# Sample-state outer products of layer 0 from stacked (head, token) rows on four TensorE row groups

## The edit

Once per mixer ScalarE gathers the sample columns of the four heads' keys and values (`gathered`, 8 blocks of 32 columns), TensorE transposes them in two steps, and ScalarE copies the result to `stacked`, whose 128 rows are (head, token). One GpSimd product makes `vbs` for all heads. The prompt's states are multiplied on their own, and the sample states in two halves of four sequences: in each, one 32-row matmul for each head, at rows 32h to 32h + 31, into a bank of its own. VectorE updates half by half; the mLSTM decay is applied ahead of that (`m_decay`), partly ahead of the 1/std. The mLSTM weights reach a column of (head, token) by two DMAs and a VectorE product (`wls`). Four warming matmuls (`warm(4, 3)`) follow the first mLSTM half, and the order of the output units' banks changes.

```diff
+            def stack_heads(p, bank):
+                pe.wait_ge(*at(p + "gath", 1))
+                for part in range(2):
+                    last = tr(PS[:, bank, 128 * part:128 * part + 128], gathered[:, 4 * part:4 * part + 4, :].rearrange("p a b -> p (a b)"), 128)
+                last.then_inc(s(p + "stack_pe"), 1)
+            def prompt_state(p, bank):
+                for h in range(H):
+                    c = slice(128 * h, 128 * h + 128)
+                    for i in range(2):
+                        mm(PS[:, bank, c], ktok[:, i, c], vd[:, i, h, :], start=i == 0, stop=False)
+                    last = mm(PS[:, bank, c], ktok[0:R2, 2, c], tail[0:R2, h, :], start=False, stop=True)
+                last.then_inc(s(p + "state_pe"), 1)
+            def sample_states(p, half, banks):
+                for h in range(H):
+                    r = slice(TS * h, TS * h + TS)
+                    last = mm(PS[:, banks[h], :], stacked[r, 0, :], vbs[r, 4 * half:4 * half + 4, :].rearrange("p a b -> p (a b)"),
                               start=True, stop=True)
                 last.then_inc(s(p + "state_pe"), 1)
...
             head_vars("r_")
+            pe.wait_ge(*at("m_att", 4))
+            stack_heads("r_", 5)
             unit0(25)
             pe.wait_ge(*at("r_vd", 1))
-            pe.wait_ge(*at("m_att", 4))
-            r_state(0, [at("r_rstd", 1)])
+            pe.wait_ge(*at("r_rstd", 1))
+            prompt_state("r_", 0)
             unit0(26)
-            r_state(1, [])
+            pe.wait_ge(*at("r_vb", 1))
+            sample_states("r_", 0, RBANKS)
             unit0(27)
-            r_state(2, [at("r_stu", 1)])
+            pe.wait_ge(*at("r_stu", 4))
+            sample_states("r_", 1, RBANKS)
             unit0(28)
-            r_state(3, [at("r_stu", 2)])
...
             partial(34, carried("m_o", stB, 3, 1))
+            pe.wait_ge(*at("m_oev", 3))
+            stack_heads("m_", 4)
             partial(35, None)
...
-            m_state(0, [at("half_ev", 8)])
-            m_state(1, [at("m_rstd", 1)])
+            prompt_state("m_", 5)
+            pe.wait_ge(*at("half_ev", 8))
+            pe.wait_ge(*at("m_stack", 1))
+            pe.wait_ge(*at("m_vb", 1))
+            pe.wait_ge(*at("m_rstd", 1))
+            sample_states("m_", 0, MBANKS)
+            warm(4, 3)
...
                 if n == 36:
-                    m_state(2, [at("m_stu", 1)])
-                if n == 37:
-                    m_state(3, [at("m_stu", 2)])
+                    pe.wait_ge(*at("m_stu", 4))
+                    sample_states("m_", 1, MBANKS)
...
                 if n == 24:
+                    A(gathered, P[:, 4:12, TP:T], COPY).then_inc(s("r_gath"), 1)
                     act.wait_ge(*at("r_cent", 1))
                     A(xT[:, 4:8, :], xT[:, 0:4, :], SQR).then_inc(s("r_sq"), 1)
                 if n == 25:
+                    unstack("r_", 5)
                     tables()
                     act.wait_ge(*at("r_var", 1))
...
+            m_decay(0)
+            m_decay(1)
             unit0_lo(38)
+            m_decay(2)
             dve.wait_ge(*at("m_rstd", 1))
...
+            m_decay(3)
             x_lo("out", 1, mix, 4)
             m_update(0)
-            m_update(1)
...
-            m_update(2)
             unit0_lo(39)
-            m_update(3)
+            m_update(1)
```

More of the change, by code:

```diff
@@ L41 @@
           mask=(4 * T + 4 * ATT, ATT), gq=(4 * T + 5 * ATT, 128),
-          gk=(128 + 4 * T + 5 * ATT, 8), gk2=(136 + 4 * T + 5 * ATT, 36), blk=(172 + 4 * T + 5 * ATT, 9))
+          gk=(128 + 4 * T + 5 * ATT, 8), gk2=(136 + 4 * T + 5 * ATT, 36), blk=(172 + 4 * T + 5 * ATT, 9),
+          gks=(181 + 4 * T + 5 * ATT, 8), blks=(189 + 4 * T + 5 * ATT, 8))
 C1 = dict(incl=(0, T), strict=(T, T), same8=(2 * T, T), eye=(3 * T, T), gla=(4 * T, T), rst=(5 * T, T),
           seg9=(6 * T, SEGS * R2), blk=(6 * T + SEGS * R2, 9), tri=(6 * T + SEGS * R2 + 9, 64))
-N0, N1 = 181 + 4 * T + 5 * ATT, 6 * T + SEGS * R2 + 73
+N0, N1 = 197 + 4 * T + 5 * ATT, 6 * T + SEGS * R2 + 73
 C4 = dict(rst0=(0, T), rneg=(T, T), rstg=(2 * T, T))
@@ L282, in build @@
         ROW = [dring[0:4, N4 + 344 * i:N4 + 344 * (i + 1)] for i in range(8)]
-        vb = [carve(dring, 4480, 1152, SEGS, 128), carve(dring, 0, 1152, SEGS, 128)]
+        gathered = carve(dring, 768, 256, 8, 32)
+        stacked, tail, vbs = carve(dring, 0, 256, 2, 128), carve(dring, 256, 512, 4, 128), carve(dring, 4480, 1024, NB, 128)
+        wcol, wls = carve(arena, 9108, 1), carve(arena, 9112, 8)
         mixf, zf = mix[:].rearrange("p a b -> p (a b)"), zT[:].rearrange("p a b -> p (a b)")
@@ L419, in build @@
         o_rows = nc.dram_tensor("o_rows", [LAST, D], F32, kind="Internal").ap()
+        wrow = nc.dram_tensor("weight_row", [4, 32], F32, kind="Internal").ap()
         rowd = nc.dram_tensor("row_copies", [4, 4, 344], F32, kind="Internal").ap()
@@ L435, in build @@
         GPAIRS = [(4, 7), (5, 7), (0, 1), (2, 3)]
-        RPAIRS = [(4, 5), (1, 2), (4, 5), (1, 2)]
-        MPAIRS = [(4, 7), (0, 1), (4, 7), (0, 1)]
+        RBANKS, MBANKS = (1, 2, 4, 5), (4, 7, 0, 1)
         LCHUNK = [(1, 2, 3), (4, 5, 6)]
@@ L554, in _ @@
             sp.wait_ge(*at("m_out", 1))
-            sp.wait_ge(*at("m_state_pe", 4))
+            sp.wait_ge(*at("m_state_pe", 3))
             over_halves(ffn_half)
@@ L804, in r_out @@
                 out_mm(bank, values(h), h, "later")
[L806 to L810, removed]
             def m_scores(h, bank, free):
@@ L824, in m_out @@
                 out_mm(num, values(h), h, "later")
[L826 to L830, removed]
             pe.wait_ge(*at("xlo", 2))
@@ L890, in _ @@
             head_vars("r_")
+            pe.wait_ge(*at("m_att", 4))
+            stack_heads("r_", 5)
             unit0(25)
             pe.wait_ge(*at("r_vd", 1))
-            pe.wait_ge(*at("m_att", 4))
-            r_state(0, [at("r_rstd", 1)])
+            pe.wait_ge(*at("r_rstd", 1))
+            prompt_state("r_", 0)
             unit0(26)
-            r_state(1, [])
+            pe.wait_ge(*at("r_vb", 1))
+            sample_states("r_", 0, RBANKS)
             unit0(27)
-            r_state(2, [at("r_stu", 1)])
+            pe.wait_ge(*at("r_stu", 4))
+            sample_states("r_", 1, RBANKS)
             unit0(28)
-            r_state(3, [at("r_stu", 2)])
             m_tokens(0, 3, at("r_rstd", 1))
             unit0(29)
-            m_tokens(1, 4, at("r_stu", 3))
-            m_tokens(2, 5, at("r_stu", 3))
+            m_tokens(1, 4, at("r_stu", 7))
+            m_tokens(2, 5, at("r_stu", 8))
             m_tokens(3, 3, at("m_tok", 1))
@@ L910, in _ @@
             pe.wait_ge(*at("ld_stB", 16))
-            m_out(0, 1, 2, at("r_stu", 4))
+            m_out(0, 1, 2, at("r_stu", 8))
             unit0(31, carried("m_o", stB, 0, 1))
@@ L936, in _ @@
             pe.wait_ge(*at("m_vd", 1))
-            m_state(0, [at("half_ev", 8)])
-            m_state(1, [at("m_rstd", 1)])
-            OBANK = [2, 3, 6, 4, 7, 0, 1, 5]
-            OFREE = [at("m_rstd", 1), at("m_rstd", 1), at("m_nst", 1), at("m_stu", 3), at("m_stu", 3), at("m_stu", 4), at("m_stu", 4), at("m_pst", 1)]
+            prompt_state("m_", 5)
[5 more added lines that the diff above has]
+            warm(4, 3)
+            OBANK = [2, 3, 6, 5, 4, 7, 0, 1]
+            OFREE = [at("m_rstd", 1), at("m_rstd", 1), at("m_nst", 1), at("m_pst", 1), at("m_stu", 5), at("m_stu", 6), at("m_stu", 7), at("m_stu", 8)]
             pe.wait_ge(*at("xlo", 4))
@@ L1397, in m_tok, with unstack @@
                 A(dst[0:n, i, :], PS[0:n, bank, :], COPY).then_inc(s("m_tok"), 1)
+            def unstack(p, bank):
+                act.wait_ge(*at(p + "stack_pe", 1))
+                A(stacked, PS[:, bank, 0:256].rearrange("p (a b) -> p a b", a=2), COPY).then_inc(s(p + "stack"), 1)
             for c in range(2):
@@ L1434, in _ @@
                 if n == 29:
-                    act.wait_ge(*at("r_state_pe", 4))
+                    act.wait_ge(*at("r_state_pe", 1))
                     A(pst[:], PS[:, 0, :].rearrange("p (a b) -> p a b", a=4), COPY).then_inc(s("r_pst"), 1)
@@ L1443, in _ @@
                 if n == 31:
+                    A(gathered, P[:, 20:28, TP:T], COPY).then_inc(s("m_gath"), 1)
                     m_tok(4, 4)
@@ L1463, in _ @@
             unit0_hi(37)
+            unstack("m_", 4)
             act.wait_ge(*at("m_oev", 4))
             norm("m_", lambda: unit0_hi(38))
+            act.wait_ge(*at("m_state_pe", 1))
+            act.wait_ge(*at("st_rp", 16))
+            A(pst[:], PS[:, 5, :].rearrange("p (a b) -> p a b", a=4), COPY).then_inc(s("m_pst"), 1)
             x_hi("out", 1, mix, at("m_out", 1))
             unit0_hi(39)
-            act.wait_ge(*at("m_state_pe", 4))
-            act.wait_ge(*at("st_rp", 16))
-            A(pst[:], PS[:, 5, :].rearrange("p (a b) -> p a b", a=4), COPY).then_inc(s("m_pst"), 1)
             def layer_norm(p, scaled, where=None, gain=None, squared=lambda: None):
```

(59 more changed lines are left out.)

## The computation

```python
def _retention_step(S, inp, log_gamma):
    q, k, v = inp
    ...
    k_dec = k * jnp.exp((c - 1.0 - t[None, :]) * log_gamma[:, None])[:, :, None]
    S = jnp.exp(c * log_gamma)[:, None, None] * S + jnp.einsum('bhsd,bhse->bhde', k_dec, v)
    return S, o

def _mlstm_step(carry, inp):
    ...
    w_last = jnp.exp(b[..., -1:] - b + it - m_new[..., None])
    decay = jnp.exp(b[..., -1] + m - m_new)
    C = decay[..., None, None] * C + jnp.einsum('bhs,bhsd,bhse->bhde', w_last, k, v)
    n = decay[..., None] * n + jnp.einsum('bhs,bhsd->bhd', w_last, k)
    return (C, n, m_new), h
```

## Baseline

| What | Value |
| --- | --- |
| time, median of 3 runs | 1475.88 us (1474.56 to 1477.16) |
| profiled execution, its own time | 1474.52 us |
| its span in the profile | 1472.7 us |
| TensorE (PE) busy | 1390.2 us, 94% of the span |
| VectorE (DVE) busy | 1002.9 us, 68% |
| ScalarE (ACT) busy | 721.6 us, 49% |
| GpSimd (POOL) busy | 262.1 us, 18% |
| chain of work that ended last | PE 77%, DVE 11%, DMA 5%, ACT 4%, issue 3% |

### Its profile

One profiled execution on the slowest core, in us unless ns is written; L12 is line 12 of the kernel. 1 busy time (PEld: TensorE's weight loads), 2 busy tenths in 40 slices (PEclk: granted clock), 3 DMA queues, 4 the chain that ended last, 5 costly groups with the idle time before them and its releaser, 6 DMA issues.

```text
span 1472.7 us, 18505 instructions
## 1 busy us (share of the span) xinstructions
PE 1390.2 (94%) x7966; PEld 1194.6 (81%) x7966; DVE 1002.9 (68%) x931; ACT 721.6 (49%) x603; POOL 262.1 (18%) x179
## 2 busy tenths in 40 slices
PE   7999998999999989999998897999999999999994
PEld 6998876899999788997568475888888888888882
DVE  4834476554454569653865755888888888888886
ACT  3524322432332486321221435776777677777771
POOL 0401312000000021001420030000000004267761
PEclk9999998999999999999798988999999999999997
DMA  6623635645524052212336176999999993400003
GB/s 247 227 98 98 217 100 158 199 123 190 160 87 150 10 166 97 77 44 58 90 120 223 49 285 246 365 395 373 386 365 389 385 385 122 171 15 15 15 15 101
DMA packets 81930, 258.31 MB, mean 175 GB/s; under 512 B 11840, under 2 KB 48020, under 8 KB 69048
## 3 DMA queue, kind: packets, MB, share of 16 engines
q1 hardware_dynamic: 66008, 224.46, 42.0%
q0 software_dynamic: 15840, 32.67, 7.2%
HBM read 309.56 MB, written 16.72 MB: 222 GB/s over the span
## 4 chain that ended last, share of the span: by engine, by line
PE 77%; DVE 11%; DMA 5%; ACT 4%; issue 3%; POOL 0%; POOLq 0%; SPq 0%; DVEq 0%; ACTq 0%
PE PS L611 11%; PE PS L613 10%; PE PS L612 10%; PE PS L1272 7%; PE PS L1270 7%; PE PS L1275 7%; DMA u_raw<-in_w_moe 3%; PE PS L1293 3%; PE PS L1297 3%; PE PS L1294 3%; PE PS L596 3%; PE PS L982 2%; ACT u_hi L1678 1%; PE PS L729 1%; PE PS L735 1%
## 5 line engine op out<-in xcount | busy, mean ns | idle before, releaser
L2563 DVE TENSOR_TENSOR u_lo<-u_raw,u_hi 128x2816 fp32r<-128x2816 f32 x144 | 443.0, 3090 | 104.3 <-ACT u_hi L1678 103.6
L1678 ACT ACTIVATE u_hi<-u_raw 128x2816 fp32r<-128x2816 f32 x144 | 368.2, 2562 | 161.2 <-DMA u_raw<-in_w_moe 111.9
L611 PE MATMUL PS<-x_in_hi,p_hi 128*128 128x304 f32 x480 | 155.8, 324 | 13.7 <-DVE x_in_lo L1953 10.6
L613 PE MATMUL PS<-x_in_hi,p_lo 128*128 128x304 f32 x480 | 147.1, 307 | 0.0
L612 PE MATMUL PS<-x_in_lo,p_hi 128*128 128x304 f32 x480 | 146.8, 306 | 0.0
L1270 PE MATMUL PS<-u_hi,xg_hi 128*128 128x512 f32 x576 | 140.5, 376 | 4.9 <-DVE xg_lo L2645 2.5
L1272 PE MATMUL PS<-u_hi,xg_lo 128*128 128x512 f32 x576 | 141.4, 377 | 0.0
L1275 PE MATMUL PS<-u_lo,xg_hi 128*128 128x512 f32 x576 | 140.3, 375 | 0.0
L1899 POOL DMA_INDIRECT u_raw<-in_w_moe,wpick x48 | 122.2, 2546 | 92.9 <-PE PS L1275 65.6
L611 PE MATMUL PS<-x_out_hi,w_parts 128*128 128x304 f32 x416 | 127.9, 307 | 6.6 <-DVE x_out_lo L1953 6.6
L613 PE MATMUL PS<-x_out_hi,w_parts 128*128 128x304 f32 x416 | 126.9, 305 | 0.0
(11 more groups left out here) (525 smaller groups left out, 2481.8 us busy)
## 6 DMA issues: line engine op xcount, KB each, us to landing
u_raw<-in_w_moe SPq DMA_DIRECT2D x96, 1408.0 KB, 8.4
p_raw<-in_w_first SPq DMA_DIRECT2D x40, 512.0 KB, 3.6
p_raw<-in_w_second SPq DMA_DIRECT2D x28, 512.0 KB, 3.5
dring<-in_ffn_w_down SPq DMA_DIRECT2D x8, 1408.0 KB, 6.4
wring<-in_ffn_w_gate SPq DMA_DIRECT2D x9, 1024.0 KB, 5.4
wring<-in_ffn_w_up SPq DMA_DIRECT2D x9, 1024.0 KB, 8.1
wring<-in_w_out SPq DMA_DIRECT2D x2, 2048.0 KB, 7.8
o_rows<-zT POOLq DMA_DIRECT2D x6, 512.0 KB, 6.2
```

Of the source, the lines that this page charges most:

```text
L611: mm(out, w[0], x[0], start=start, stop=False)
L613: return mm(out, w[1], x[0], start=False, stop=stop)
L1678: A(uhi[n % HIS][:], uraw[n % RAW][:], COPY).then_inc(s("u_hi"), 1)
L2563: TT(ulo[n % RAW][:], uraw[n % RAW][:], uhi[n % HIS][:].bitcast(F32), SUB).then_inc(s("u_lo"), 1)
```

## Forecast, written ahead of the run

TensorE was taken to set the pace in layer 0's state updates. Gains of 3.7 (retention) + 5.2 - 0.3 (mLSTM) + 1.3 (clock) = 9.9 us took 1475.9 to 1466.0 us, range 1460.5 to 1472.0.

## Measured

Faster: a run takes 1.0% less time than it did.

The changed kernel took 1463.06 us (median of 4 runs, 1462.77 to 1464.94), the kernel before 1476.52 us beside it (4 runs, 1474.56 to 1478.66): 13.5 us less, ratio 0.9899 with a 95% interval of 0.9879 to 0.9920. The forecast was 1466.0 us.

The account below looks back on a forecast made before the run.

Parts of the forecast that it names:

- A set of four products at 1.5 us: Layer 0's sample products on TensorE: a set of four 512-column products on four row groups was taken at 1.5 us.
- the case of full overlap: Sample products of layer 0: if four row groups run fully together, a set costs 0.86 us.
- head-by-head overlap: Sample products: a head's first instruction only overlaps the second of the head before, so a set costs 2.15 us.
- Retention, 3.7 us: Layer 0's retention: 10.3 us become 2.6 + 2 x 1.5 + 0.3, 1/std about 0.7 us later; gain 3.7 us.
- GpSimd left out, since it is not among TensorE's waits: Layer 0's state updates: GpSimd is not among TensorE's waits, so no gain was counted for it.
- Behind the wait for the split mixer output: mLSTM's last two heads: 2 x 2.58 + 1.5 us become one 1.5 us set, gain 5.2, less 0.3; clock 1.3 us.
- The half-counted clock: Output unit after mLSTM's wait, 6.1 us at clock 0.55: warming may give back 2.7 us, counted half, 1.3 us.
- The transposes' 0.3 us: mLSTM in layer 0: the added transposes on TensorE were to cost 0.3 us of the gain.
- The opposing case: Layer 0: serial row groups, 1/std over 1 us later, clock falling in the new wait; 1477 us; chance of slower 0.05.

## Looking back

### Why the prediction was right, and where its terms were off

The forecast was 9.9 us less, 1466.0 us, in a range of 1460.5 to 1472.0; measured were 13.5 us less, 1463.06 us. The main cause is the one forecast: layer 0's state updates hold TensorE up less, and four 512-column products on four row groups run nearly together, 1.07 to 1.14 us a set. With each head's product put on all 128 rows, and nothing else changed, no two run together and a set takes 3.43 us. The stretch from retention's first mean product to the first layer norm then takes 133.3 us; the changed kernel takes 125.0 us and the kernel before 139.8 us, all three at the upper clock up to the mLSTM's 1/std. So 8.3 of the 14.8 us by which the changed kernel leads there are the row groups', up to 2.3 us of them because the warming products behind a 3.43 us set end later than the wait that they bridge. The other 6.5 us stand without row groups too: VectorE's scalings freed of GpSimd, fewer waits and a kept clock behind them. In the whole time only 2.6 to 3.3 us of this difference are seen (this 128-row kernel took 0.9916 and 0.9938 of the time before, the changed one 0.9899 and 0.9902, with overlapping intervals): behind the layer norm the changed kernel met a lower clock, below. What share of the 13.5 us at the end of the kernel is the row groups' is therefore not shown.

The page "TensorE: Matmul & The Clock Gate" of the Trainium skill, in "Part 3: Packing small matmuls — row/col tiling", gives 3.07 times for four tiles of 32 rows and 512 columns. The traces agree: 3.43 us against 1.07 to 1.14 us is 3.0 to 3.2 times.

That the forecast came within 3.6 us is in part luck. At the first layer norm its 9.9 us were 4.9 us too few, and behind it, where it counted with no loss, 4.5 us of the lead were lost (16.2 to 11.7 us in the profiles).

Term by term, at the first layer norm, where the changed kernel led by 14.8 us:

- **A set of four products at 1.5 us.** It was 1.07 to 1.14 us: the case of full overlap (0.86 us) was nearer than that of head-by-head overlap (2.15 us), of which I had taken a middle.
- **Retention, 3.7 us.** Measured 3.0 us (lead 1.4 us at its mean, 4.3 us behind it). The sets were better than forecast, but the prompt's 12 products took 4.27 us, not 2.6: I had priced all at 0.22 us by the 0.44 us that two of them took in the chain of waits, and passed over the 0.42 us that one 48-row product took right behind them. ScalarE's copies delayed the 1/std by 0.9 us (lead 1.4 to 0.5 us); 0.7 was forecast. And the second set waited 0.5 us for VectorE.
- **GpSimd left out, since it is not among TensorE's waits.** True, and the wrong question: this step failed. TensorE waited for VectorE, and VectorE was held up by GpSimd. The four scalings by the mLSTM gain took 4.83 us beside GpSimd's two 48x1152 products and 1.24 us without them, on the path, so the lead grew by 3.5 us there. The old kernel with those two products held back until the scalings were done also showed 1.24 us (its whole time, 1477.50 against 1478.63 us, gained nothing clear of noise; the products then ran beside VectorE's next work, and in its profile the clock fell once ahead of the scalings, and which of the two took the gain is open). These 3.5 us are the largest part of the 4.9 us by which the lead at the layer norm exceeds the forecast; 2.2 us more came behind the wait, and retention fell 0.7 us short.
- **Behind the wait for the split mixer output, 5.2 us of products and waits, 1.3 us of clock, less 0.3 us for transposes.** Measured 8.4 us (lead 7.8 to 16.2 us). Two heads' 5.2 us and 1.5 us of waits became one set of 1.07 us, 5.6 us. The half-counted clock came back in full: unit 36 took 3.3 us at 1.00 instead of 6.1 us at 0.55, less 0.6 us by which the warming outlasted the wait. These make 7.8 of the 8.4 us; where the rest comes from is not shown, and neither the earlier decays nor the new order of banks was tested alone. With the warming products left out the clock fell in a wait of 2.7 us and the unit took 6.3 us. The transposes' 0.3 us did not show in the mLSTM part, whose lead stayed at 4.3 us up to its 1/std.
- **What the forecast left out: the lead is not kept.** From 17.8 us at the start of GLA's sample states it fell to 11.7 us at the end of the profile. The stretch from GLA's sample states through its norm took 54.0 us at a clock of 0.84 instead of 51.7 us at 0.90, the router 20.5 us at 0.83 instead of 18.9 us at 1.00, and the start of the experts 90.2 us instead of 88.7 us, with no instruction of these stretches changed. A second profile showed the same. The first two losses stood also with all four heads on one row group (54.0 and 20.5 us), and neither with the products on all 128 rows (51.9 to 52.0 and 19.0 us) nor with the warming left out (51.7 and 18.9 us); why stays open. The third is no mark of the change: the 128-row kernel took 87.6 and 90.7 us there.

The opposing case, serial row groups and 1477 us, did not happen; with all four heads put on one row group the kernel took 1479.56 us, level with the 1478.63 us of the kernel before beside it. There the clock fell too, in the middle of 32-row products, so this time is not the cost of serial products alone.

### What to carry to other kernels

Put short-contraction products on row groups of their own, issued one after another into separate banks: a set of four took 1.07 to 1.14 us so, and 4.32 us on one row group, with the clock falling in it. When an engine on the path waits for VectorE, look at what GpSimd runs at that moment and compare the same kind of VectorE instruction elsewhere: an engine that nobody waits for can still set the pace. Price matmuls of one chain by their own rows, also those with fewer rows, and read a gain at the end of the changed stage as well as at the end of the kernel.

### What the runs showed of the hardware

- The granted clock can fall while TensorE is busy without a gap: with four heads' 32-row products on one row group a set took 4.32 us instead of 3.43 us, and the next unit ran at 0.51; TensorE's last gap before it, 1.0 us, had ended at 136.7 us, and the clock fell after 146 us. In this profile the mean clock was below 1.00 in three of the four sets. The same 512 columns on 128 rows, 3.43 to 3.63 us a set, kept 1.00 in all eight sets of two profiles.
- GpSimd and VectorE hold each other up: scalings 1.24 to 4.83 us, a two-input split 1.43 to 2.25 us, a two-input decay 1.22 to 3.13 us beside 48x1152 products, and two of these products 4.18 us with VectorE idle, 5.38 us beside the scalings. The page "SBUF — State Buffer" of the Trainium skill, in "Who interferes with whom", says that VectorE instructions in its two-port modes, or with two SBUF inputs while GpSimd reads SBUF, contend with GpSimd for a shared pair of ports, and that this is an exclusive lock. These rows agree that the two slow each other; that it is by a lock they do not show.
- Executions of one kernel on one chip spread by 7 to 13 us in these three cases, in each the fastest at the highest mean granted clock: the kernel before from 1473.86 us (0.970) to 1483.51 us (0.964), the changed one from 1457.13 us (0.974) to 1469.87 us (0.964), the 128-row one from 1465.72 us (0.975) to 1472.86 us (0.966).
